# Attention units that hold all four heads of a token tile where their scores fit two PSUM banks

**Trace summary.** One profiled execution on the slowest core, in us unless ns is written; L12 is line 12 of the kernel. 1 busy time (PEld: TensorE's weight loads), 2 busy tenths in 40 slices (PEclk: granted clock), 3 DMA queues, 4 the chain that ended last, 5 costly groups with the idle time before them and its releaser, 6 DMA issues.

```text
span 1967.2 us, 25331 instructions
## 1 busy us (share of the span) xinstructions
PE 1901.2 (97%) x9070; PEld 1256.1 (64%) x9070; DVE 1134.8 (58%) x2175; ACT 477.4 (24%) x1048; POOL 398.4 (20%) x310
## 2 busy tenths in 40 slices
PE   9999999999999999999699999999999999999993
PEld 5655658756665546888465556586566655468882
DVE  4788732644787866111657886436458788641126
ACT  3133313343220011111132333132432300111112
POOL 1322233122220012000324222421222200210013
PEclk9999999999999999999899999999999999999997
DMA  4555677422328406999832112122223392179996
GB/s 179 204 203 203 224 276 269 183 92 86 124 94 325 151 36 224 407 400 369 326 108 113 75 75 76 43 86 81 86 86 118 127 352 86 71 284 425 377 372 236
DMA packets 77916, 376.33 MB, mean 191 GB/s; under 512 B 6705, under 2 KB 15281, under 8 KB 64578
## 3 DMA queue, kind: packets, MB, share of 16 engines
q1 hardware_dynamic: 43154, 260.35, 34.3%
q10 hardware_dynamic: 26000, 82.90, 10.9%
q0 software_dynamic: 8640, 31.46, 4.2%
HBM read 262.44 MB, written 113.30 MB: 191 GB/s over the span
## 4 chain that ended last, share of the span: by engine, by line
PE 90%; DVE 5%; DMA 3%; ACT 1%; issue 1%; POOL 1%; ACTq 0%; DVEq 0%; SPq 0%; POOLq 0%
PE bank L1038 41%; PE bank L2183 9%; PE bank L2042 8%; PE bank L2067 6%; PE bank L2218 4%; PE bank L1051 3%; PE bank L1064 2%; PE bank L1091 2%; PE bank L1129 2%; PE bank L750 2%; PE bank L1103 1%; PE bank L1228 1%; PE bank L733 1%; PE bank L2175 1%; PE bank L2192 1%
## 5 line engine op out<-in xcount | busy, mean ns | idle before, releaser
L1038 PE MATMUL bank<-x,ring 128*128 128x384 f32 x1056 | 359.4, 489 | 2.3 <-issue 2.3
L1038 PE MATMUL bank<-hT,ring 128*128 128x384 f32 x1056 | 359.1, 489 | 0.1
L1038 PEld LDWEIGHTS bank<-x,ring 128*128 128x128 f32 x1056 | 195.4, 190 | 135.7 <-issue 12.7
L1038 PEld LDWEIGHTS bank<-hT,ring 128*128 128x128 f32 x1056 | 195.7, 190 | 134.6 <-issue 11.3
L1533 DVE SCALAR_TENSOR_TENSOR reg_a<-cvx,pp,reg_a 128x783 f32<-128x783 f32 x120 | 142.6, 1189 | 4.3
L1292 ACT ACTIVATE sums<-bank 128x384 f32<-128x384 f32 x132 | 64.9, 491 | 242.8 <-PE bank L1038 237.3
L2581 DVE SCALAR_TENSOR_TENSOR prob<-prob,bank 128x256 f32<-128x256 f32 x30 | 12.6, 421 | 178.7 <-ACT prob L2298 178.7
L1476 DVE SCALAR_TENSOR_TENSOR gbuf<-bank,sums 128x384 f32<-128x384 f32 x96 | 53.5, 557 | 85.8 <-PE bank L1038 77.6
L1813 POOL TENSOR_TENSOR ring<-dg,ring 128x512 f32<-128x512 f32 x24 | 34.0, 1416 | 257.0 <-PE bank L1038 257.0
L2266 ACT ACTIVATE prob<-x 128x1024 f32<-128x1024 f32 x12 | 12.7, 1058 | 291.7 <-DVE x L2431 291.7
L2042 PE MATMUL bank<-oT,reg_a 128*128 128x384 f32 x256 | 82.9, 486 | 0.0
(11 more groups left out here) (389 smaller groups left out, 3285.3 us busy)
## 6 DMA issues: line engine op xcount, KB each, us to landing
ring<-in_wd SPq DMA_DIRECT2D x26, 2048.0 KB, 9.3
blocks<-hT SPq DMA_DIRECT2D x16, 3072.0 KB, 22.4
gate_dram<-gbuf ACTq DMA_DIRECT2D x64, 384.0 KB, 2.3
ring<-gate_dram SPq DMA_DIRECT2D x16, 1536.0 KB, 7.4
ring<-in_we SPq DMA_DIRECT2D x8, 2048.0 KB, 14.7
hT<-blocks ACTq DMA_DIRECT2D x26, 512.0 KB, 9.5
wide<-in_we SPq DMA_DIRECT2D x6, 2048.0 KB, 23.9
oT<-in_we SPq DMA_DIRECT2D x6, 2048.0 KB, 21.9
```

Of the source, the lines that this page charges most:

```text
L1038: mm = nc.tensor.matmul(bank[i % 2][:, 0:HALF], w[:, k, :], a[:, k, :], start=(k == 0 and r in (0, 1, 3)), stop=(k == 3), skip_group_check ...
```

**Starting point.**

| | before |
|---|---|
| time, median of 3 runs | 1967.38 us (1967.2 to 1969.23) |
| span of the profiled execution | 1967.2 us |
| TensorE matmul busy | 1901.2 us (97%) |
| VectorE busy | 1134.8 us (58%) |
| ScalarE busy | 477.4 us (24%) |
| GpSimd busy | 398.4 us (20%) |
| chain that ended last | TensorE 90%, VectorE 5%, DMA 3% |

**Computes.**

```python
def neighbourhood_attention(q, k, v, rpb):
    ...
    s = jnp.einsum('brnqhd,brjnkhd->bhrnqjk', qg, k_blk).astype(F32) * HEAD_DIM ** -0.5 + bias[None]
    p = jax.nn.softmax(s.reshape(*s.shape[:-2], -1), axis=-1).reshape(s.shape)
    o = jnp.einsum('bhrnqjk,brjnkhd->brnqhd', p.astype(v.dtype), v_blk)
    ...
def blocked_gqa(q, k, v):
    ...
        s = jnp.einsum('bqhgd,bkhd->bhgqk', q_blk, k).astype(F32) * HEAD_DIM ** -0.5
        p = jax.nn.softmax(s, axis=-1).astype(v.dtype)
        return jnp.einsum('bhgqk,bkhd->bqhgd', p, v)
    ...
def hybrid_mixer(h, ...):
    u = jnp.einsum('bsd,dc->bsc', h, w_in)
    ...
    g = jax.nn.sigmoid((jnp.einsum('bsd,dc->bsc', h, w_gate) + b_gate).astype(F32)).reshape(bsz, seq, N_BRANCHES, D_MODEL)
    merged = jnp.sum(g * proj, axis=2).astype(h.dtype)
    return jnp.einsum('bsd,de->bse', merged, w_out)
```

**Change tried.** A unit now names a list of head pairs. In "na", each of the six tiles is one unit with both pairs (four heads); in "at", the two prompt tiles are such units, and the four sample tiles, with 512 keys, stay two units each. That makes 10 and 6 units a layer in place of 12 and 12. A unit of two pairs writes the scores of both side by side into each of the two banks; maximum and scaling run over both in one instruction, the exponential once for each pair. Products in each attention stay 42 and 36 in number and are dealt to the new units; the convolution's taps are dealt over 52 steps in place of 54. In "at" the values of both pairs, which share the keys' heads, are one matmul for each block of keys.

```diff
-ATT_UNITS = T * HEADS
-ATT_PAIRS = ATT_UNITS // 2
+
+
+ATT_HEADS = {"at": [(t, hps) for t in range(T) for hps in (((0, 1),) if t < GROUPS[0][1] else ((0,), (1,)))],
+             "na": [(t, (0, 1)) for t in range(T)]}
+AT_SCORES, NA_SCORES = 2 * len(ATT_HEADS["at"]), 2 * len(ATT_HEADS["na"])
...
-    def attention(name, fill, conv=False, late=(), extra=None):
-        late = list(late)
-        pairs = [(name, tile, hp) for tile in range(T) for hp in range(HEADS // 2)]
-        for i, u in enumerate(pairs):
-            gate(fill(i), conv)
-            turned = late.pop(0) if late else ()
-            if turned:
-                add("turn", *turned)
+    def next_steps(units, i, conv=False):
+        if i + 1 < len(units):
+            add("most", *units[i + 1])
+            add("exp", *units[i + 1])
+        if conv:
+            add("conv")
+        if i + 1 < len(units):
+            add("norm", *units[i + 1])
+
+    def grouped_attention(fill):
+        units = [("at", *unit) for unit in ATT_HEADS["at"]]
+        for i, u in enumerate(units):
+            n = len(u[2])
+            gate(fill(i) * n + n - 1, True)
             if i == 0:
-                add("score", *pairs[1])
+                add("score", *units[1])
             add("ptrans", *u)
-            if i + 1 < len(pairs):
-                add("most", *pairs[i + 1])
-                add("exp", *pairs[i + 1])
-            if conv:
-                add("conv")
-            if i + 1 < len(pairs):
-                add("norm", *pairs[i + 1])
-            gate(2, conv)
+            next_steps(units, i, True)
+            gate(1 + n, True)
             add("attend", *u)
-            if i + 2 < len(pairs):
-                add("score", *pairs[i + 2])
-            for step in (extra or {}).get(i, ()):
+            if i + 2 < len(units):
+                add("score", *units[i + 2])
+
+    def neighbourhood(turned, extra):
+        units = [("na", *unit) for unit in ATT_HEADS["na"]]
+        for i, u in enumerate(units):
+            gate(1)
+            if i == 0:
+                add("score", *units[1])
+            if 2 * i in turned:
+                add("turn", *turned[2 * i])
+            add("ptrans", *u)
+            next_steps(units, i)
+            gate(2)
+            for step in extra.get(2 * i, ()):
+                add(*step)
+            gate(1)
+            if 2 * i + 1 in turned:
+                add("turn", *turned[2 * i + 1])
+            gate(2)
+            add("attend", *u)
+            if i + 2 < len(units):
+                add("score", *units[i + 2])
+            for step in extra.get(2 * i + 1, ()):
                 add(*step)
 
     def first_scores(name):
         for kind in ("score", "most", "exp", "norm"):
-            add(kind, name, 0, 0)
+            add(kind, name, *ATT_HEADS[name][0])
...
-    attention("at", lambda i: 2 - i % 2, conv=True)
+    grouped_attention(lambda i: 2 - i % 2)
...
-    attention("na", lambda i: 1, late=[(), ()] + [("am", t) for t in range(T)],
-              extra={0: [("bounds", 0)], 1: [("bounds", 1)], 2: [("rowsout",)], 4: [("rowsin", 0)],
+    neighbourhood({t + 2: ("am", t) for t in range(T)},
+              {0: [("bounds", 0)], 1: [("bounds", 1)], 2: [("rowsout",)], 4: [("rowsin", 0)],
...
-        negm, rsum, rrec = small[:, 192:194], small[:, 194:196], small[:, 196:198]
+        negm, rsum, rrec = small[:, 192:196], small[:, 196:200], small[:, 300:304]
...
-            def score(i, name, tile, hp):
+            def score(i, name, tile, hps):
...
+                S = key_tiles(name, tile) * P
+                for j, hp in enumerate(hps):
+                    for s in range(2):
+                        part, to = slice(HD * s, HD * s + HD), slice(j * S, (j + 1) * S)
+                        if is_edge(name, tile):
+                            for e in range(2):
+                                mm = nc.tensor.matmul(bank[4 + s][64 * e:64 * e + 64, to], edge_queries(naqk[part, hp, :], e),
+                                                      by_column(naqk[part, 2 + hp, :], 48 * e, 1, 16), start=True, stop=True)
+                        else:
+                            if name == "at":
+                                q, k = att[part, hp, tq], att[part, 2, tk]
+                            elif is_band(name, tile):
+                                q = band_queries(naqk[part, hp, :], tile)
+                                k = by_column(naqk[part, 2 + hp, :], 16 * (tile - GROUPS[0][1]), 2, 16)
+                            else:
+                                q, k = naqk[part, hp, tq], naqk[part, 2 + hp, tk]
+                            mm = nc.tensor.matmul(bank[4 + s][:, to], q, k, start=True, stop=True)
+                        if j == len(hps) - 1:
+                            mm.then_inc(score_mm, 1)
+
+            def ptrans(i, name, tile, hps):
+                n, m = key_tiles(name, tile), len(hps)
                 for s in range(2):
                     pe.wait_ge(scaled, 2 * i + s + 1)
                     if i >= 1:
                     elif s == 1:
                         pe.wait_ge(turn_ev, at[("turn", "qk", T - 1)])
                     for k in range(n):
-                        mm = nc.tensor.transpose(pt_bank[s][:, k * P:(k + 1) * P], prob[:, s, k * P:(k + 1) * P], ident)
+                        for j in range(m):
+                            mm = nc.tensor.transpose(pt_bank[s][:, (k * m + j) * P:(k * m + j + 1) * P],
+                                                     prob[:, s, (j * n + k) * P:(j * n + k + 1) * P], ident)
                     mm.then_inc(pt_mm, 1)
 
-            def attend(i, name, tile, hp):
-                first, n = GROUPS[tile_group(tile)][0], key_tiles(name, tile)
+            def attend(i, name, tile, hps):
+                first, n, m = GROUPS[tile_group(tile)][0], key_tiles(name, tile), len(hps)
                 pe.wait_ge(pt_ev, 2 * i + 2)
                 if is_band(name, tile) or is_edge(name, tile):
                     pe.wait_ge(na_in, 16 + 16 * GRID // EDGE)
                     evicted(pe, at[("proj", "nv", T // 2 - 1, PRODUCTS - 1)])
                 if i >= 1:
                     pe.wait_ge(head_done, i)
-                cols = [slice(P * hp + HD * s, P * hp + HD * (s + 1)) for s in range(2)]
-                if is_edge(name, tile):
-                    for e in range(2):
-                        half = slice(64 * e, 64 * e + 64)
+                if name == "at":
+
+                    for k in range(n):
                         for s in range(2):
-                            mm = nc.tensor.matmul(bank[7][HD * s:HD * (s + 1), half], nav_cols[:, 3 * e, cols[s]],
-                                                  probT[:, s, half], start=True, stop=True)
+                            mm = nc.tensor.matmul(bank[7][HD * s:HD * (s + 1), 0:m * P],
+                                                  atr[:, first + k, 384 + HD * s:384 + HD * (s + 1)],
+                                                  probT[:, s, k * m * P:(k + 1) * m * P], start=(k == 0), stop=(k == n - 1))
                     mm.then_inc(pv_mm, 1)
                     return
-                for k in range(n):
-                    for s in range(2):
-                        v = (atr[:, first + k, 384 + HD * s:384 + HD * (s + 1)] if name == "at"
-                             else nav_cols[:, tile - first + k, cols[s]] if is_band(name, tile)
-                             else nav[:, first + k, cols[s]])
-                        mm = nc.tensor.matmul(bank[7][HD * s:HD * (s + 1), 0:P], v, probT[:, s, k * P:(k + 1) * P],
-                                              start=(k == 0), stop=(k == n - 1))
+                for j, hp in enumerate(hps):
+                    cols = [slice(P * hp + HD * s, P * hp + HD * (s + 1)) for s in range(2)]
+                    if is_edge(name, tile):
+                        for e in range(2):
+                            half = slice(j * P + 64 * e, j * P + 64 * e + 64)
+                            for s in range(2):
+                                mm = nc.tensor.matmul(bank[7][HD * s:HD * (s + 1), half], nav_cols[:, 3 * e, cols[s]],
+                                                      probT[:, s, half], start=True, stop=True)
+                        continue
+                    for k in range(n):
+                        for s in range(2):
+                            v = (nav_cols[:, tile - first + k, cols[s]] if is_band(name, tile)
+                                 else nav[:, first + k, cols[s]])
+                            mm = nc.tensor.matmul(bank[7][HD * s:HD * (s + 1), j * P:(j + 1) * P], v,
+                                                  probT[:, s, (k * m + j) * P:(k * m + j + 1) * P],
+                                                  start=(k == 0), stop=(k == n - 1))
                 mm.then_inc(pv_mm, 1)
...
-            def exp(i, name, tile, hp):
+            def exp(i, name, tile, hps):
                 S = key_tiles(name, tile) * P
```

(94 more changed lines are left out.)

**After the run.** Run time stayed within half a per cent, up by 0.21%.

The changed kernel took 1972.15 us (median of 9 runs, 1969.02 to 1974.19) where the kernel before took 1967.38 us (median of 9, 1966.33 to 1970.45): a ratio of 1.0021, 95% interval 1.0012 to 1.0029. It is slower by 0.2%, 4.8 us by the medians. The profiled execution's span is 1970.4 us, with the granted clock at 0.988 of full speed as before.

The account below looks back on a forecast made before the run. The prediction took TensorE to bound the kernel: 2 to 4 us saved at unit borders against 5 to 8 us of waits, about +3 us on 1967.4, gave 1970 us, with a range of 1961 to 1980.

Parts of the forecast that it names:

- TensorE sets the pace: In the first layer's neighbourhood attention TensorE is busy all 73.00 us, so shorter VectorE or ScalarE work alone gains nothing.
- The mechanism: After a unit's transposes, the next softmax, about 5.4 us, precedes evictions; two banks allow two products, some 5.4 us.
- The waits: TensorE waiting behind longer softmaxes in neighbourhood units, at each attention's first scores and beside gate bounds: 5 to 8 us.
- The saving: Fixed cost at borders of 8 units fewer in each layer: 0.1 to 0.3 us a unit, 2 to 4 us in both.
- The prediction's sum: Whole kernel: border savings against TensorE's waits, about +3 us on 1967.4 us.
- the prediction's chances: Whole kernel's time: 0.3 faster by over 0.2%, 0.34 within 0.2%, 0.36 slower by over 0.2%.
- Its strongest other way: In the attentions the longer softmax still fits under the products, TensorE never waits, and the borders saved give 1962 us.

**Why the prediction was right, and which of its terms were too small.**

**The main cause.** The changed kernel is 4.8 us slower because its attentions lose about 12.5 us to waits of TensorE (6.2 us in layer 0, 6.4 in layer 1) and save about 7.5 us. TensorE waits for the eviction of gate and value products, which ScalarE and VectorE reach only after the softmax of the next unit. For a four-head unit of the neighbourhood that softmax takes 5.2 us in place of 3.1, and in the changed order the third product behind the transposes is due after 5.2 us in place of 6.5. With the same units, the same passes and TensorE's work in the same order, but the softmax queued one bank at a time in the loops, the kernel took 1962.91 us against 1968.09 us before (ratio 0.9969, 0.9957 to 0.9981), and the waits inside the loops were gone but for one of 0.3 us. Its four stretches are 9.0 us shorter than those of the changed kernel. So the loss is the place of the softmax in the queues, and the saving by larger units is real.

**TensorE sets the pace: right.** VectorE's busy time fell by 23.5 us and ScalarE's by 5.3 us, and the time rose. Here the engines off the path cost time only where something that TensorE needs stood behind their work.

**The mechanism: right, with one condition overlooked.** The prediction said that two product banks let TensorE run two products, some 5.4 us, while the next softmax of 5.4 us stands ahead of the evictions. The softmax took 5.2 us where GpSimd left VectorE alone, two products in a row 5.16 us, and the eviction behind the softmax 0.56 us. TensorE then waited 0.4 to 0.5 us in two later neighbourhood units and 1.0 us in the first, where one scaling took 1.75 us in place of 0.69. The Trainium skill, "TensorE: Matmul & The Clock Gate", section "Architectural detail: the array is 16× 32×32, not 1× 128×128", states that ScalarE and VectorE work off their queues strictly in order; the trace agrees, since in the first unit and in the last of these an eviction that VectorE could have made earlier starts 0.04 us behind the last scaling pass.

What the prediction overlooked is how the products are dealt. In the kernel before, the values of one unit and the scores of another stand between the second product behind the transposes and the third, so in the neighbourhood the third starts 6.5 us after the first, at 384.29 us; in the changed kernel three products stand in a row, and the third is due after 5.2 us. The second prompt unit of grouped attention shows what this does by itself, since the softmax behind its transposes is that of a two-head unit and takes 3.9 us in both kernels. VectorE's maximum, its eviction and the products around them in the timeline of the kernel before, from 134 to 147 us, with the first product of the neighbourhood unit, from the view of 377 to 391 us:

```profile
137.34 2.75 PE L1038 MATMUL bank<-x,ring 128*128 128x384 f32 x8
...
139.44 1.42 DVE L1548 TENSOR_REDUCE small<-bank 128x1 f32<-128x512 f32 x2
...
143.41 0.56 DVE L1476 SCALAR_TENSOR_TENSOR gbuf<-bank,sums 128x384 f32<-128x384 f32 x1
...
144.25 3.17 PE L1038 MATMUL bank<-hT,ring 128*128 128x384 f32 x9
...
377.81 2.75 PE L1038 MATMUL bank<-hT,ring 128*128 128x384 f32 x8
```

The same prompt unit in the changed kernel, from 132 to 143 us:

```profile
133.56 5.33 PE L1062 MATMUL bank<-x,ring 128*128 128x384 f32 x16
...
134.97 1.42 DVE L1588 TENSOR_REDUCE small<-bank 128x1 f32<-128x512 f32 x2
...
138.93 0.56 DVE L1515 SCALAR_TENSOR_TENSOR gbuf<-bank,sums 128x384 f32<-128x384 f32 x1
...
139.59 2.82 PE L1062 MATMUL bank<-hT,ring 128*128 128x384 f32 x8 [0.70 <-issue]
```

Before, the eviction ends 6.6 us after the first product starts, and the third, due after 6.9 us, does not wait; in the changed kernel it ends after 5.9 us, which is sooner, and TensorE still stands idle for 0.70 us. By an estimate from the 1.02 and 1.06 us that values and scores of a four-head unit take, leaving them behind the second product would have put the third off by 2.1 us, more than any of the waits in the neighbourhood's loop; no run tested that order.

**The waits: too small in the sum.** The prediction put them at 5 to 8 us in all; they come to some 12.5 us. Three pieces of it:

- At the neighbourhood's first scores it allowed 1 to 2 us; measured 1.4 us a layer. TensorE's order is unchanged there, so this is the longer softmax alone. At grouped attention's first scores it allowed the same; there it was 0.2 us.
- In the neighbourhood's loop it allowed 0.5 to 1 us in two or three units a layer; the products there grew by 1.2, 0.75 and 0.7 us in layer 0, some 0.2 us more than TensorE's idle time each, and by 0.3 us in a fourth unit in layer 1. Its own terms, added up for two layers, already came to 6 to 14 us, more than the 5 to 8 it used.
- In grouped attention's loop it allowed nothing. The two prompt units lose 0.9 us each there, in each layer. VectorE also has the convolution's passes there, about 1 us each; two of them stand between the maximum and the scaling behind the first unit and one behind the second, where the softmax itself had not grown.

**The saving: too small as well.** The prediction put 0.1 to 0.3 us on each of the 16 units saved, which no row of it gives, and wrote 2 to 4 us where its own terms come to 1.6 to 4.8; it is about 7.5 us, nearly 0.5 us a unit. Most of it lies where TensorE changes between kinds of matmul. Eight score records took 1.06 us in one go, four took 0.64 us, so two units of four cost 1.28; sixteen value records took 1.02 us in one go, eight took 0.58, so two of eight cost 1.16. The Trainium skill, "TensorEngine Tiling (Array Packing)", section "Key Properties", states that a change of tiling mode drains TensorE. The trace fits that: scores use 64 rows, values 64 columns and products the full array, and every block of them loses 0.1 to 0.2 us at either length. Transposes, which use the full array as products do, lose nothing behind a product: four records take 0.44 us and eight 0.87. That the drain is the reason is argued from this, not shown by a run of its own.

**The two errors cancelled.** The prediction's sum was +3 us where +4.8 us was measured: 7.5 in place of 2 to 4 us saved, 12.5 in place of 5 to 8 us waited. That 1970 us came so close to 1972.15 is luck: each term alone was off by more than the whole difference. Slower it is, clear of noise, but the interval of 0.12% to 0.29% reaches to both sides of the 0.2% at which the prediction's chances part. Its strongest other way, a softmax that stays under the products so that only the saving is left, at 1962 us, is near what the kernel does with the softmax queued by banks in the loops, at 1962.91 us. Yet 1962 us asked for a saving of 5.4 us, more than the 2 to 4 us that the prediction had estimated.

**The attentions do not act on each other.** With four-head units in grouped attention alone the stretches grew by 0.94 us in each layer there and by 0.00 us in the other; with them in neighbourhood attention alone by 1.67 and 1.43 us there and by 0.00 us in the other.

**What to carry to other kernels.**

When a unit of work is made larger, compare its longest run on the helper engines with what the main engine can do before it needs something that stands behind that run: here two products, 5.2 us, against a softmax that grew from 3.1 to 5.2 us. Count also the work that stood between and that the new order moves away: here values and scores, with which the kernel before had 6.5 us. Large units on the main engine can still have small pieces on the helpers, and the same order has to be judged place by place: bank by bank it freed the loops of their waits, made the first scores worse, and held the next scores up where the exponential reads them in their bank. Less work on every engine does not mean less time.

**What the runs showed of the hardware that was not expected.**

A scaling of 128x512 elements (a tensor-by-tensor product on VectorE) took 0.69 us alone and 1.75 us when it started 0.06 us behind a GpSimd pass of 1.27 us; where both started at 382.89 us, VectorE took 0.69 us and GpSimd 1.82 us. VectorE's pass grew by 1.06 us beside the 1.21 us that GpSimd's still had to run, and GpSimd's by 0.55 us beside a pass of 0.69 us: one of the two seems to stand still for most of the time that the other runs. The Trainium skill, "SBUF — State Buffer", section "🔬 SBUF: two separate sides", calls the port that VectorE and GpSimd share an exclusive lock, which for a VectorE instruction with two inputs in SBUF, as this scaling has, is held for a whole instruction by whichever starts first; both timings agree with that. Starts that lie closer than some 0.04 us do not tell in the trace who was first: in the kernel before, a scaling of 128x256 elements that started at 380.67 us, ahead of a GpSimd pass at 380.70, took 1.45 us in place of 0.35. So the length of a softmax on VectorE, and with it TensorE's wait, depends on where GpSimd's passes fall.
